# Four forward transforms of a long convolution as products of high and low parts

### What does this kernel compute?

```python
def bidir_long_conv(u, filt):
    n = u.shape[1]
    uf = jnp.fft.rfft(u.astype(jnp.float32), n=2 * n, axis=1)
    ff = jnp.fft.rfft(filt, axis=0)
    return jnp.fft.irfft(uf * ff[None], n=2 * n, axis=1)[:, :n].astype(u.dtype)

def hyena_mixer(xv, conv_w, conv_b, f_w1, f_b1, f_freq, f_w2, f_b2, f_w3, hy_bias):
    n = xv.shape[1]
    x0, x1, v = _split(dw_conv(xv, conv_w, conv_b), (HY_WIDTH, HY_WIDTH, HY_WIDTH))
    filt = hyena_filter(n, f_w1, f_b1, f_freq, f_w2, f_b2, f_w3)
    g = v * x1
    return x0 * (bidir_long_conv(g, filt) + g * hy_bias.astype(g.dtype))
```

### What was edited?

- The forward transform is three products of high and low parts. The table's two parts lie in the slot of `WH` and `WL` that chunk `last + 1` would take (`last` is the chunk of the last `cv` projection); a unit's input lies in the slot of chunk `last - 1` or `last`, alternating.
- ScalarE copies the transposed input from PSUM as the high part; VectorE subtracts it from PSUM for the low part and frees the bank, which ScalarE did before.
- The transposes and parts of unit 0 stand ahead of the last `cv` projection.
- No chunk beyond `last` is split before the transforms. Three are split in one piece: on ScalarE after the last forward transform, on VectorE after the last unit's spectrum.

```diff
+    def place(self, k, n):
+        return k.WH[:, n % SPL, :], k.WL[:, n % SPL, :]
+    def turned(self, k, u):
+        return [t.rearrange("p (a b) -> p a b", a=2) for t in self.place(k, self.last - 1 + u % 2)]
+    def forwards(self, k, n, f):
+        return [t[:, 512 * n + 128 * f:512 * n + 128 * f + 128] for t in self.place(k, self.last + 1)]
...
-SPEC_STEPS = [(*SPEC_UNITS[u], p) for u, p in rounds([3] * 4)]
+SPEC_STEPS = [(u, p) for u, p in rounds([3] * 4) if (u, p) != (0, 0)]
...
+def turn_unit_act(k, act, L, u):
+    q, c = SPEC_UNITS[(u + 2) % 4]
+    act.wait_ge(*k.PE.at("weights", L.last - 1 + u % 2))
+    if u > 1:
+        act.wait_ge(*k.PE.at("even2", "u", q, c, 1, 1))
+    for tb in range(2):
+        act.wait_ge(*k.PE.at("even2", "gt", u, tb))
+        act.e.activation(L.turned(k, u)[0][:, tb, :], k.ps.of("even2", "gt", u, tb), ACT.Copy).then_inc(
+            *act.done("even2", "gt", u, tb))
+def turn_unit_dve(k, dve, L, u):
+    gh, gl = L.turned(k, u)
+    for tb in range(2):
+        dve.wait_ge(*k.ACT.at("even2", "gt", u, tb))
+        dve.e.tensor_tensor(gl[:, tb, :], k.ps.of("even2", "gt", u, tb), gh[:, tb, :].bitcast(F32), ALU.subtract).then_inc(
+            *dve.done("even2", "gt", u, tb))
+        k.ps.free(dve, "even2", "gt", u, tb)
...
 def even2_pe(k, pe):
...
+        if j == 7:
+            turn_unit_pe(k, pe, L, 0)
         project(k, pe, (s, "cv", j), "e_w_in", 16 + j, rhs, 512, ready)
...
         elif p == 1:
-            for tb in range(2):
-                pe.wait_ge(*k.ACT.at(s, "gt", q, c, tb))
-            g = L.GT.of(s, q, c)
+            pe.wait_ge(*k.DVE.at(s, "table"))
+            pe.wait_ge(*k.DVE.at(s, "gt", u, 1))
+            gh, gl = L.turned(k, u)
             for fb in range(2):
                 for part in range(2):
                     b = k.ps.take(pe, s, "u", q, c, fb, part)
                     for n in range(2):
-                        mm = pe.e.matmul(b, L.dft(n, 2 * part + fb), g[:, n, :], start=n == 0, stop=n == 1)
+                        mm = three(pe, b, L.forwards(k, n, 2 * part + fb), (gh[:, n, :], gl[:, n, :]), n == 0, n == 1)
...
 def even2_act(k, act):
...
-        cast_to(k, act, k.ws.chunk(s, "cv", j) + 2)
+        cast_to(k, act, min(k.ws.chunk(s, "cv", j) + 2, L.last))
+        if j == 7:
+            act.wait_ge(*k.PE.at("weights", before(k, L.last + 1)))
+            act_(L.place(k, L.last + 1)[0], k.C("dft"), ACT.Copy).then_inc(*act.done(s, "table"))
+            turn_unit_act(k, act, L, 0)
...
+    act.wait_ge(*k.PE.at(s, "u", *SPEC_UNITS[3], 1, 1))
+    cast_to(k, act, L.last + 3)
     act.mark(s, "convolved")
...
 def even2_dve(k, dve):
...
+        if (u, p) == (3, 1):
+            rest_to(k, dve, L.last + 3)
     dve.mark(s, "convolved")
```

More of the change, by code:

```diff
@@ L1807, in __init__ @@
         self.HF, self.G = view(0, 4, 1024), view(4096, 8, 512)
-        self.GT = k.ring("e2gt", [view(8192 + 1024 * i, 2, 512) for i in range(2)])
         self.SPC = k.ring("e2sp", [view(10240 + 512 * i, 512) for i in range(6)])
@@ L1819, in __init__ @@
         self.HH, self.Y = k.rview(0, 8, 512), k.rview(8192, 8, 512)
-        self.dft = lambda n, f: k.C("dft")[:, 512 * n + 128 * f:512 * n + 128 * f + 128]
+        self.last = k.ws.chunk("even2", "cv", 7)
         self.XT = k.ring("e2xt", [k.C("dft")[:, 256 * i:256 * i + 256] for i in range(2)])
         self.idft = lambda f: k.C("idft")[:, 256 * f:256 * f + 256]
+    def place(self, k, n):
[4 more added lines that the diff above has]
+        return [t[:, 512 * n + 128 * f:512 * n + 128 * f + 128] for t in self.place(k, self.last + 1)]
     def mags(self, c, n):
@@ L1884, in filter_pe @@
         for n in range(2):
-            mm = pe.e.matmul(b, L.dft(n, f), src[:, n, :], start=n == 0, stop=n == 1)
+            mm = pe.e.matmul(b, k.C("dft")[:, 512 * n + 128 * f:512 * n + 128 * f + 128], src[:, n, :], start=n == 0,
+                             stop=n == 1)
         mm.then_inc(*pe.done(s, "hf", c, f))
@@ L1994, in split_dve, with turn_unit_pe @@
     dve.e.tensor_tensor(lo, src, hi.bitcast(F32), ALU.subtract).then_inc(*dve.done(s, kind, j, "yl"))
+def turn_unit_pe(k, pe, L, u):
+    q, c = SPEC_UNITS[u]
+    for tb in range(2):
+        b = k.ps.take(pe, "even2", "gt", u, tb)
+        c0 = 256 * q + 128 * tb
+        for jj in range(4):
+            pe.wait_ge(*k.DVE.at("even2", "g", 4 * c + jj))
+            t = pe.e.transpose(b[:, 128 * jj:128 * jj + 128], L.G[:, 4 * c + jj, c0:c0 + 128], k.ident)
+        t.then_inc(*pe.done("even2", "gt", u, tb))
+def turn_unit_act(k, act, L, u):
[9 more added lines that the diff above has]
+    gh, gl = L.turned(k, u)
+    for tb in range(2):
+        dve.wait_ge(*k.ACT.at("even2", "gt", u, tb))
+        dve.e.tensor_tensor(gl[:, tb, :], k.ps.of("even2", "gt", u, tb), gh[:, tb, :].bitcast(F32), ALU.subtract).then_inc(
+            *dve.done("even2", "gt", u, tb))
+        k.ps.free(dve, "even2", "gt", u, tb)
 def even2_pe(k, pe):
@@ L2014, in even2_pe @@
             k.ps.drop("mod", SEAM_GROUP[s] if j == 0 else 7)
-    for q, c, p in SPEC_STEPS:
+    for u, p in SPEC_STEPS:
+        q, c = SPEC_UNITS[u]
         if p == 0:
-            for tb in range(2):
[L2018 to L2023, removed]
+            turn_unit_pe(k, pe, L, u)
         elif p == 1:
-            for tb in range(2):
-                pe.wait_ge(*k.ACT.at(s, "gt", q, c, tb))
-            g = L.GT.of(s, q, c)
+            pe.wait_ge(*k.DVE.at(s, "table"))
+            pe.wait_ge(*k.DVE.at(s, "gt", u, 1))
+            gh, gl = L.turned(k, u)
             for fb in range(2):
@@ L2031, in even2_pe @@
                     for n in range(2):
-                        mm = pe.e.matmul(b, L.dft(n, 2 * part + fb), g[:, n, :], start=n == 0, stop=n == 1)
+                        mm = three(pe, b, L.forwards(k, n, 2 * part + fb), (gh[:, n, :], gl[:, n, :]), n == 0, n == 1)
                     mm.then_inc(*pe.done(s, "u", q, c, fb, part))
-            L.GT.free(pe, s, q, c)
         else:
@@ L2168, in even2_act @@
     for j in range(8):
-        cast_to(k, act, k.ws.chunk(s, "x1", j) + 2)
+        cast_to(k, act, min(k.ws.chunk(s, "x1", j) + 2, L.last))
         x = k.sq.take(act, s, "x1", j)
         conv3_act(k, act, s, "x1", j, x, k.P("ecw", 24 + 8 + j), k.P("ecb", 8 + j))
-        cast_to(k, act, k.ws.chunk(s, "cv", j) + 2)
+        cast_to(k, act, min(k.ws.chunk(s, "cv", j) + 2, L.last))
[3 more added lines that the diff above has]
+            turn_unit_act(k, act, L, 0)
         conv3_act(k, act, s, "cv", j, L.G[:, j, :], k.P("ecw", 24 + 16 + j), k.P("ecb", 16 + j))
-    for q, c, p in SPEC_STEPS:
+    for u, p in SPEC_STEPS:
         if p == 0:
[L2176 to L2180, removed]
+            turn_unit_act(k, act, L, u)
+    act.wait_ge(*k.PE.at(s, "u", *SPEC_UNITS[3], 1, 1))
+    cast_to(k, act, L.last + 3)
     act.mark(s, "convolved")
@@ L2301, in even2_dve @@
     for j in range(8):
-        rest_to(k, dve, k.ws.chunk(s, "x1", j) + 2)
+        rest_to(k, dve, min(k.ws.chunk(s, "x1", j) + 2, L.last))
         conv3_dve(k, dve, s, "x1", j, k.sq.of(s, "x1", j), k.P("ecw", 8 + j), k.P("ecw", 48 + 8 + j))
@@ L2309, in even2_dve @@
             mod_turn_dve(k, dve, 7)
-        rest_to(k, dve, k.ws.chunk(s, "cv", j) + 2)
+        rest_to(k, dve, min(k.ws.chunk(s, "cv", j) + 2, L.last))
+        if j == 7:
+            hi, lo = L.place(k, L.last + 1)
+            dve.wait_ge(*k.ACT.at(s, "table"))
+            v.tensor_tensor(lo, k.C("dft"), hi.bitcast(F32), ALU.subtract).then_inc(*dve.done(s, "table"))
+            turn_unit_dve(k, dve, L, 0)
         conv3_dve(k, dve, s, "cv", j, L.G[:, j, :], k.P("ecw", 16 + j), k.P("ecw", 48 + 16 + j))
@@ L2316, in even2_dve @@
             mod_unit_dve(k, dve, 19 + 2 * j)
-    for q, c, p in SPEC_STEPS:
-        if p == 1:
+    for u, p in SPEC_STEPS:
+        q, c = SPEC_UNITS[u]
+        if p == 0:
+            turn_unit_dve(k, dve, L, u)
+        elif p == 1:
             cc = slice(512 * c, 512 * c + 512)
```

### Where does the old version spend its time?

How to read it: one execution, slowest core, us unless ns; L and a number is a source line. 1 busy time by engine, 2 the same in 40 slices (tenths; PEclk the granted TensorE clock), 3 DMA queues, 4 the chain that set the end, 5 groups by cost and what they waited for, 6 DMA issues and landing times.

```text
span 1693.2 us, 23429 instructions
## 1 busy us (share of the span) xinstructions
PE 1604.6 (95%) x9108; PEld 1347.8 (80%) x9108; DVE 1075.9 (64%) x1999; ACT 828.4 (49%) x1511; POOL 146.1 (9%) x145
## 2 busy tenths in 40 slices
PE   7988999989989999989999998999997979999998
PEld 7977999878778888867678876887787868787886
DVE  6777777776677868755664657325556665454665
ACT  5855555555656555532204455533334255545564
POOL 0110111110001213100000010000001000000000
PEclk9999999999999999999999999999998989999999
DMA  7535655553354545434302111224422314142333
GB/s 250 173 110 205 222 188 187 175 189 114 113 199 157 191 137 171 145 121 172 114 1 75 51 50 38 87 88 169 142 75 100 104 56 137 67 136 84 115 112 124
DMA packets 61886, 217.69 MB, mean 129 GB/s; under 512 B 7888, under 2 KB 8144, under 8 KB 61648
## 3 DMA queue, kind: packets, MB, share of 16 engines
q1 hardware_dynamic: 58608, 212.40, 37.3%
q10 hardware_dynamic: 3168, 3.80, 0.7%
HBM read 215.09 MB, written 1.05 MB: 128 GB/s over the span
## 4 chain that ended last, share of the span: by engine, by line
PE 67%; DVE 12%; ACT 10%; issue 8%; POOL 2%; ACTq 1%; DMA 0%; DVEq 0%; POOLq 0%
PE PS L328 18%; PE PS L330 17%; PE PS L329 17%; DVE WL L304 3%; ACT WH L293 3%; PE PS L2666 2%; PE PS L2032 2%; PE PS L2041 2%; POOL AR L1548 2%; PE PS L485 1%; PE PS L779 1%; PE PS L2106 1%; PE PS L2083 1%; ACT TMP L396 1%; PE PS L2697 1%
## 5 line engine op out<-in xcount | busy, mean ns | idle before, releaser
L304 DVE TENSOR_TENSOR WL<-RAWB,WH 128x1024 fp32r<-128x1024 f32 x346 | 426.7, 1238 | 245.2 <-ACT WH L293 239.5
L328 PE MATMUL PS<-RH,WH 128*128 128x256 f32 (+1 forms) x1560 | 505.1, 324 | 17.0 <-DVE WL L304 4.2
L329 PE MATMUL PS<-RH,WH 128*128 128x256 f32 (+1 forms) x1560 | 492.8, 316 | 0.0
L330 PE MATMUL PS<-RH,WL 128*128 128x256 f32 (+1 forms) x1560 | 492.5, 316 | 0.0
L293 ACT CAST WH<-RAWB 128x1024 fp32r<-128x1024 f32 x346 | 358.5, 1041 | 238.7 <-PE PS L330 183.7
L328 PEld LDWEIGHTS PS<-RH,WH 128*128 128x128 f32 x1560 | 300.7, 193 | 51.5 <-issue 11.8
L328 PE MATMUL PS<-WH,RH 128*128 128x512 f32 (+1 forms) x768 | 306.4, 399 | 13.5 <-DVE WL L304 8.5
L329 PEld LDWEIGHTS PS<-RH,WH 128*128 128x128 f32 x1560 | 301.2, 193 | 17.8 <-issue 0.2
L330 PEld LDWEIGHTS PS<-RH,WL 128*128 128x128 f32 x1560 | 300.6, 193 | 18.4
L329 PE MATMUL PS<-WL,RH 128*128 128x512 f32 (+1 forms) x768 | 297.7, 388 | 0.0
L330 PE MATMUL PS<-WH,RH 128*128 128x512 f32 (+1 forms) x768 | 297.3, 387 | 0.0
(11 more groups left out here) (353 smaller groups left out, 1639.7 us busy)
## 6 DMA issues: line engine op xcount, KB each, us to landing
RAWB<-ws SPq DMA_DIRECT2D x394, 512.0 KB, 3.5
TMP<-gains ACTq DMA_DIRECT2D x8, 256.0 KB, 3.1
CS<-cs SPq DMA_DIRECT2D x1, 1472.0 KB, 8.5
X<-x SPq DMA_DIRECT2D x2, 512.0 KB, 4.0
X<-ctx SPq DMA_DIRECT2D x2, 512.0 KB, 7.1
AR<-dec ACTq DMA_DIRECT2D x2, 512.0 KB, 7.1
out<-X SPq DMA_DIRECT2D x4, 256.0 KB, 2.0
AR<-rgw SPq DMA_DIRECT2D x1, 512.0 KB, 5.0
```

Of the source, the lines that this page charges most:

```text
L304: dve.e.tensor_tensor(k.WL[:, i % SPL, :], k.RAWB[:, i % RAW, :], k.WH[:, i % SPL, :].bitcast(F32), ALU.subtract).then_inc(*dve.done("wl", i))
L328: pe.e.matmul(o, wh, xh, start=first, stop=False)
L329: pe.e.matmul(o, wh, xl, start=False, stop=False)
L330: return pe.e.matmul(o, wl, xh, start=False, stop=last)
```

### What were the times without the change?

| | us |
|---|---|
| median of 3 runs | 1692.65 |
| the profiled execution, own time | 1695.21 |
| its span in the trace | 1693.2 |
| TensorE (PE) busy in the span | 1604.6 (95%) |
| VectorE (DVE) busy | 1075.9 (64%) |
| ScalarE (ACT) busy | 828.4 (49%) |
| forward transforms (L2032) | from 832.52 to 875.79 |
| backward transforms (L2041) | from 847.20 to 889.60 |

### Faster or slower?

Run time stayed within half a per cent, down by 0.33%.

The changed kernel takes 1687.10 us (median of 14 runs, 1682.35 to 1691.33) against 1693.11 us before (median of 14 runs, 1689.45 to 1698.34). The ratio is 0.9967 with a 95% interval of 0.9957 to 0.9977, that is 5.6 us less, with 3.9 to 7.3 us in the interval; the two medians differ by 6.0 us. The profiled execution has a span of 1686.2 us at a mean granted clock of 0.984; before it was 1693.2 us at 0.982.

A forecast was written before the change was run, and what follows sets the result against it. The prediction took TensorE to bound the changed stretch: 1692.65 us before, less 6.1 us for cheaper transforms and a vanished wait, plus 0.3 us allowed for VectorE, gave 1686.8 us, between 1684.3 and 1690.0 us.

The forecast's parts named there:

- TensorE bounds the stretch: In the changed stretch: TensorE is the bound, waits running from transform to transform, with 0.19 us of waiting for ScalarE.
- Four transforms, from 27.7 to 21.8 us: TensorE's forward transforms: four in plain float32, 27.7 us, become 96 products of parts at 0.227 us, 21.8 us; 5.9 us less.
- The transposes of the first unit "only move": First unit's transposes, on TensorE: they only move, and the 0.19 us wait goes with them; 6.1 us saved in all.
- VectorE keeps up, only just at the start; 0.3 us allowed: VectorE per unit 11.3 us against TensorE's 13.2 us; at the start ends within some 0.1 us, so 0.3 us allowed.
- Three chunks split late do no harm: Weight chunks split behind the last spectrum: ready about 5 us ahead of the first attention projection.
- The route to a slower kernel: VectorE's low parts hold PSUM banks; TensorE waits some 3 us per unit, late chunks delay projection: 1698 us; slower, 0.05.

### Why was the prediction right?

The forecast was 1686.8 us, in a range of 1684.3 to 1690.0 us; the kernel took 1687.1 us, a ratio of 0.9967 (0.9957 to 0.9977). The forecast's saving was 5.8 us, from a median before of 1692.65 us; measured are 5.6 us by the ratio and 6.0 us between the medians of 14 runs each (1693.11 us before). The main cause is the price of the forward transforms' products on TensorE: three products of high and low parts take less time than one product in plain float32. With only these put back to plain float32, and all else as changed, the kernel took 1692.46 us, 0.9998 of the time before, and the stretch from the last `x1` projection to the next projection went from 58.87 to 64.45 us; before the change it was 64.93 us.

- **TensorE bounds the stretch.** This held before and after: the chain before was nearly all TensorE's, and after the change TensorE is busy 58.60 of 58.60 us.
- **Four transforms, from 27.7 to 21.8 us.** The forecast took 0.227 us a product, the pace of the projection just ahead. Measured: 5.47 us a transform, 21.9 us in all, 5.8 us less against the forecast's 5.9 us. The Trainium skill, page "FP8 and Floating Point Precision", section "TensorE Precision Notes", says that true float32 is four passes through the array, the products of high and low parts. The traces agree: a plain product of 512 columns took 0.86 us, near four times 0.227 us, and the change makes three of the four. Two products in place of three, in an experiment, shortened the stretch by another 3.28 us and not by the 7.3 us that TensorE's work alone would give, since VectorE was then the bound.
- **The transposes of the first unit "only move".** The forecast put nothing on their move but the end of a wait of 0.19 us. Their own work does only move, and the total came out well: 6.06 us in the stretch against 6.1 us. But the gain depends on the move far more than that says. With three products and these transposes left behind the last projection, the kernel took 1692.93 us (ratio 0.9993, 0.9980 to 1.0006), and the stretch in its trace was 63.27 us, 4.4 us longer than with them ahead of it: TensorE stood idle for 2.71 us until VectorE had done the short convolution and the first low parts, and its first seven products afterwards, at a granted clock of 0.53, took another 1.6 us more than at the full clock. This is one execution, the slowest of twelve; whether the clock fell in the others is not known. The two parts of the change do not add up: in the traces the products without the move give 1.66 us, the rest of the change with plain products 0.48 us, all together 6.06 us.
- **VectorE keeps up, only just at the start; 0.3 us allowed.** The forecast had the first unit's spectrum and the second unit's forward transform end within 0.1 us of each other; the margin was 0.43 us. The first unit's spectrum ended at 840.36 us, and the backward transform that needs it followed at 840.79 us behind the second unit's forward transform, with no wait. So the 0.3 us was not needed; it is small beside the spread of the runs, and that the forecast time lies so near the measured one says nothing about it. With two products in place of three TensorE waited 3.19 us at that place.
- **Three chunks split late do no harm.** VectorE had them ready 5.6 us ahead of the first attention projection, where the forecast said about 5 us:

```profile
871.10 3.49 DVE L304 TENSOR_TENSOR WL<-RAWB,WH 128x1024 fp32r<-128x1024 f32 x3
```

The projection starts at 880.23 us right behind the last backward transform, and TensorE has no wait there.

The route to a slower kernel, PSUM banks held until VectorE's subtraction and TensorE waiting for each unit, did not come about: in the stretch the trace has no wait of TensorE.

### What carries over to other kernels?

Where plain float32 products bound a stretch, price them by the distance of starts in the same trace: here 0.86 us for 512 columns against 3 x 0.227 us for parts. Then look at who makes the parts and when the first are needed. The work on the other engines costs nothing while they have idle time, but the first unit's parts had to be made ahead of the last projection: left behind it, they cost 4.4 of the 6.06 us in the trace. And see what is the next bound: here VectorE lies 3.3 us below TensorE, so a further saving on the forward transforms pays only that far.

### What did the runs show of the hardware?

- After 2.71 us without a product, TensorE was granted 0.53 of its clock for the next 3.2 us; in another kernel of this study it stood idle for 3.19 us and went on at 1.00. These are close to the lower and at the upper of the two levels, 1.2 and 2.4 GHz. Ahead of both pauses it had been busy without a gap, at 1.00, for at least 9.7 and 10.3 us. The length of a pause alone did not tell whether the clock would fall, as far as one execution of each kernel shows. The windows of the kernel with two products (columns as above):

```profile
836.30:839.50 3.20, 0.06 (x1) 0.00 (x0) 3.10 (x6) 0.00 (x0) 0.00 (x0) 1.00 0.00 0
839.50:842.70 3.20, 3.15 (x15) 2.79 (x16) 3.17 (x6) 0.00 (x0) 0.00 (x0) 1.00 0.00 0
```

- The products of parts of 512 columns start 0.43 us apart at the lower level and 0.227 us at the upper. The Trainium skill, page "TensorE: Matmul & The Clock Gate", section "Wait — 56ns, not 53.3ns?", states 426.7 and 215.7 ns for 512 columns. The first agrees; for the second the measured 227 ns decides. Plain float32 products come nearer: two records 0.43 us apart each, 0.215 us for a quarter of the product. What makes up the difference of 12 ns was not tested.
